# S5 mixer: chunk states joined in pairs, half as many scan steps, loads on two queues

## The chip, the cores and the metric

The kernel runs on one core of a Trainium2 chip. The metric is the device time of one execution in microseconds; of several executions the median counts. The core has five instruction streams that run beside each other and meet only at semaphores: PE (matrix multiply), DVE (VectorE), ACT (ScalarE), POOL (GpSimd) and SP, which here only issues transfers. The transfers (DMA) are carried out by 16 DMA engines that all queues share.

## What is computed

The reference is a two-layer backbone over 512 latent and 256 context tokens of width 1024. Each layer is a mixer and then a sparse mixture of experts. The change touches the mixer of the second layer alone, a bidirectional grouped state-space layer (S5) with a gated output:

```
for di, rev in enumerate((False, True)):
    lam_bar, b_bar, c_mat = ...                       # complex, 64 states for each of 64 groups of 16 channels
    _, h_ctx = s5_scan(u_c, lam_bar, b_bar, c_mat, 0, rev, need_ctx)     # h = lam_bar * h + b_bar u
    yl_d, _  = s5_scan(u,   lam_bar, b_bar, c_mat, h_ctx, rev, True)
    y = y + yl_d
val, gt = split(gelu(y) @ glu_w + glu_b)              # glu_w is 1024 x 2048
x = x + g1 * (val * sigmoid(gt))
```

The scan along the tokens is the serial part. Everything is float32.

## The kernel before

`program` calls, one after the other: `prepare`, the first mixer, the experts of layer 0, `s5_mixer` and the experts of layer 1. Each block ends with a barrier of all engines. The change is inside `s5_mixer` (from L1979 on); its parts, with the names that the steps use:

- **Sizes.** Eight consecutive steps of the sequence (`SL`) are one chunk, so there are `NCC`=32 context chunks and `NCL`=64 latent chunks, `NCK`=96 in all. `VH` holds for each chunk one complex state of 64 groups: 128 partitions x 96 chunks x 2 (real, imaginary) x 64 groups. Partitions 0 to 63 run forwards, 64 to 127 backwards. A block `b` is `GB`=8 groups, and there are `NB`=8 blocks.
- **Input.** SP loads the two halves of the experts' result, `moe_acc`, into `X` (in `XS`) and `X1` (in `ZU`), 96 partitions wide, four pieces of 768 KB of each (L2099). DVE adds the halves (L2251). The norm, the transposes on PE (L2403) and the modulation on DVE and ACT give `U`.
- **V.** 16 steps `hb`, each with one 512 KB load `R` (`s5_r`, SP, L2109; slots are reused once `v_mm` says that the matmuls of an earlier step are done), 8 matrix products (16 records at L2415) and copies out of PSUM into `VH` by ACT (L2198, L2199) and DVE (L2311, L2312).
- **Scan.** DVE alone. Five tree levels over the context chunks (L2329 to L2334) and then `STEPS`=63 serial steps over the latent chunks (L2340 to L2345), four instructions each. `lam[:, level]` holds the factors for a distance of 1, 2, 4, 8, 16 chunks.
- **Beside the scan.** PE works through `for b in range(NB)` at L2435: the products with the Toeplitz blocks `Tb` (L2440, T(b) below) and between them eight products with the halves of the late modulation weights `w` (L1613). The first three halves are loaded by ACT's queue (L2192), the other five by SP (L2115); each is 2 MB. Every `Tb` block is eight transfers of 64 KB into 16 partitions each, issued by GpSimd (L2155), the first two once six V steps are done.
- **After the scan.** DVE (L2351) and ACT (L2203) write the states of a block into `SV`; this memory holds one of the modulation weights too, so DVE first waits for `mod_mm`, the eighth product. PE adds `from_states(b)` (L2454), which needs the weights `s5_w` (1 MB, L2112, L2118, L2131), ACT does the gelu, PE turns it (`turn`, L2465), and ACT and DVE copy it out. Then come the 256 matmuls of the gated product, the GLU (L2485), whose weights are `glu_half(0)` and `glu_half(1)`, 4 MB each (L2124); SP issues the first after T(7) and the context levels.

What holds the order around the change:

```
sp.wait_ge(S['t_mm'], NB)
sp.wait_ge(S['rec'], CTX_OPS + 1)
glu_half(0)
for b in range(NW, NB):
    sp.wait_ge(S['o_mm'], b - NW + 1)
    sp.dma_start(Wb[b % NW], io['s5_w'][:, b]).then_inc(w_in[b % NW], 16)
```

Of the kernel before, what the change touches and what calls it, by code (L numbers as in the profile page):

```python
# [2020 lines left out]
def s5_mixer(nc, io, st):  # L2021
# [7 lines left out]
    with nc.cleanup_on_exit(), ctx:  # L2029
# [3 lines left out]
        def sem(name):  # L2033
# [42 lines left out]
                 "xn_act warm uT_mm u_mul u_done u_act v_mm va_done vd_done powers rec t_mm sf_done sb_done o_mm z_done "  # L2076
# [10 lines left out]
        XN_DVE = 5  # L2087
        CTX_OPS, STEPS = 4 * 5, NCL - 1
# [5 lines left out]

        @block.sync
        def _(sp):
            for j in range(4):
                for part, dst in zip(parts, (X, X1)):
                    sp.dma_start(dst[:, 2 * j:2 * j + 2, :], part.rearrange("(t c) d -> c t d", t=SL)[:, 2 * j:2 * j + 2, :])\  # L2099
                      .then_inc(x_in[j], 16)  # L2100
            for hb in range(NHB):
# [7 lines left out]
                sp.dma_start(Rflat[hb % NR], io['s5_r'][:, hb]).then_inc(r_in[hb % NR], 16)  # L2109
            sp.wait_ge(S['v_mm'], NHB)  # L2110
# [30 lines left out]
        def _(pool):  # L2141
# [8 lines left out]
            pool.wait_ge(S['v_mm'], 6)  # L2150
            for b in range(NB):
                if b >= 2:
                    pool.wait_ge(S['t_mm'], b - 1)
                for s in range(SL):
                    pool.dma_start(Tb[b % 2][s * SI:(s + 1) * SI],  # L2155
                                   io['s5_kt'][b * GB:(b + 1) * GB, 0:SI, (7 - s) * SI:(7 - s) * SI + P]
                                   .rearrange("g j c -> j g c")).then_inc(t_in[b % 2], 16)

        @block.scalar
        def _(act):  # L2160
            for s in range(2):
# [63 lines left out]
            act.wait_ge(S['rec'], CTX_OPS + 4 * STEPS + 1)  # L2225
# [16 lines left out]
        def _(dve):  # L2242
            done = Counter(dve, S['chain'])
            for _ in range(20):
                done(dve.memset(sqr[:, 0, 0, 0:1], 0.0))
                done.wait()
# [45 lines left out]
            for j in range(4):  # L2292
# [11 lines left out]
                for s, c in ((0, slice(0, NCL)), (1, slice(NCL, NCK))):  # L2304
                    dve.tensor_tensor(dst[:, :, :, c], dst[:, :, :, c], vb(2 * s, c.stop - c.start), ALU.add).then_inc(S['u_done'], 2)
            for hb in range(NHB):
# [6 lines left out]
            dve.wait_ge(S['va_done'], 2 * NHB)  # L2313
            dve.wait_ge(S['vd_done'], 2 * NHB)

            dve.wait_ge(S['xres_in'], 16 * 8)
            dve.sem_inc(S['rec'], 1)
            at = 1
            for level in range(5):
# [16 lines left out]
            for q in range(STEPS):  # L2336
                prev, here = VH[:, NCC - 1 + q], VH[:, NCC + q]
                a, b = t1[:, q % 2], t2[:, q % 2]
                dve.wait_ge(S['rec'], at)
                dve.tensor_tensor(a, prev, lam[:, 0, 0], ALU.mult).then_inc(S['rec'], 1)  # L2340
                dve.tensor_tensor(b, prev, lam[:, 0, 1], ALU.mult).then_inc(S['rec'], 1)
# [5 lines left out]
            dve.wait_ge(S['rec'], at)  # L2347

# [10 lines left out]
            for b in range(NB):  # L2359
                states(b)  # L2360
            dve.wait_ge(S['o_mm'], NW)
            for b in range(0, NB, 2):
                turned(b)
# [175 lines left out]
```

## Time and profile before

| | us |
|---|---|
| median of 3 runs | 2533.62 |
| lowest, highest | 2523.18, 2539.66 |
| the profiled execution, its own time | 2531.7 |
| its span in the trace | 2530.0 |
| the second mixer in the trace | 1463.3 to 1787.5 |
| V, first matmul to last copy | 1515.9 to 1558.5 |
| scan on DVE | 1558.5 to 1644.1 |
| states to the start of the GLU | 1644.1 to 1672.4 |
| GLU on PE | 1672.4 to 1782.6 |

Over the whole span PE is busy for 2149.9 us and DVE for 1093.8. The mean granted clock of PE is 0.949 of full speed. Most of the program is the experts, which the change leaves alone. The times of the trace count from the start of the span.

### The profile page before, as it was taken

The page shows a single profiled execution, that of the slowest core. Times are in us where ns is not written, and L with a number is a line of the kernel's source. Part 1 is how long each engine was busy: PE and PEld are TensorE (multiplying, and loading weights), DVE is VectorE, ACT ScalarE, POOL GpSimd, SP SyncE. Part 2 cuts the span into 40 slices and gives each one's busy share as a digit, 9 for nine tenths or more (in the row PEclk, how much of TensorE's full clock was granted, in tenths as well). Part 3 has the DMA queues.
Part 4 walks back from the last instruction along what each step waited for, and adds up shares of the span by engine and source line. Part 5 has one row for each costly group of instructions (what it writes and reads, how often), then busy time and mean ns, then how long its engine had stood idle before and what let it go on. Part 6 is the DMA issues. An engine that isn't in the chain of part 4 may idle for free. (4 is left out here: it accounts for less than half of the span.)

```text
span 2530.0 us, 40010 instructions
## 1 busy us (share of the span) xinstructions
PE 2149.9 (85%) x11733; PEld 1195.4 (47%) x11734; DVE 1093.8 (43%) x2365; ACT 509.4 (20%) x945; POOL 466.2 (18%) x423
## 2 busy tenths in 40 slices
PE   5889999897999999999999817399789999987874
PEld 4665445744544444444444416164444444444442
DVE  8854375924533333333333347932432222222222
ACT  3443233602121111111111033030221111100000
POOL 1000000002022222222222303100112222232322
PEclk8999999997999999999999958699899999999998
DMA  9971002004699999999999588840499999799996
GB/s 358 379 263 46 33 34 83 1 1 154 272 336 355 353 351 360 361 354 354 357 357 337 155 227 266 259 143 0 159 371 379 354 362 359 274 392 366 375 382 219
DMA packets 166453, 666.70 MB, mean 264 GB/s; under 512 B 37666, under 2 KB 40706, under 8 KB 122714
## 3 DMA queue, kind: packets, MB, share of 16 engines
q1 hardware_dynamic: 113314, 564.71, 58.5%
q0 software_dynamic: 38208, 69.04, 11.6%
q10 hardware_dynamic: 14840, 31.76, 3.4%
q8 instruction: 54, 0.88, 0.1%
q14 instruction: 37, 0.30, 0.0%
HBM read 617.29 MB, written 86.09 MB: 278 GB/s over the span
## 5 line engine op out<-in xcount | busy, mean ns | idle before, releaser
L1518 PE MATMUL banks_l<-slotw_l,xTw_l 128*128 128x512 f32 x800 | 358.3, 601 | 27.6 <-issue 27.6
L1529 PE MATMUL banks_l<-slotn_l,xTn_l 128*64 128x256 f32 x2816 | 325.0, 383 | 37.0 <-issue 37.0
L1529 PEld LDWEIGHTS banks_l<-slotn_l,xTn_l 128*64 128x64 f32 x2816 | 211.9, 137 | 181.4 <-issue 107.3
L1518 PEld LDWEIGHTS banks_l<-slotw_l,xTw_l 128*128 128x128 f32 x800 | 148.6, 191 | 239.2 <-issue 239.2
L1568 PE MATMUL banks_l<-slotn_l,late_l 128*64 128x512 f32 x704 | 189.9, 615 | 19.5 <-DVE late_l L1356 17.7
L1547 PE MATMUL banks_l<-slotw_l,late_l 128*128 128x512 f32 x400 | 191.8, 602 | 15.4 <-DVE late_l L1338 15.4
L977 POOL DMA_INDIRECT xgw_l<-moe_h,idxw_l x58 | 60.5, 1043 | 741.4 <-DVE idxw_l L1288 490.1
L1005 POOL DMA_INDIRECT moe_acc<-late_l,idxn_l x88 | 151.2, 1719 | 183.5 <-DMA moe_acc<-late_l,idxn_l 165.5
L1335 DVE TENSOR_TENSOR late_l<-late_l,banks_l 128x256 f32<-128x256 f32 x50 | 21.1, 421 | 240.1 <-ACT late_l L1107 240.1
L556 PE MATMUL ps_a<-W_a,hT_a 128*128 128x512 f32 x288 | 124.1, 592 | 0.0
L1107 ACT ACTIVATE late_l<-banks_l 128x256 f32<-128x256 f32 x50 | 19.2, 384 | 509.6 <-PE banks_l L1518 509.6
L983 POOL DMA_INDIRECT xgn_l<-moe_h,idxn_l x96 | 102.6, 1069 | 94.0 <-DVE idxn_l L1285 66.4
L1270 DVE TENSOR_TENSOR onehotn_l<-iota_slot_l,rank_l 128x512 bf16 (+1 forms) x98 | 79.3, 809 | 87.0 <-issue 87.0
L2485 PE MATMUL ps_s<-UV_s,ZU_s 128*128 128x512 f32 x256 | 110.1, 592 | 0.7 <-ACT ZU_s L2213 0.7
L1112 ACT ACTIVATE late_l<-banks_l 128x128 f32<-128x128 f32 x88 | 24.4, 278 | 419.8 <-PE banks_l L1529 419.8
L937 POOL IOTA slotw_l<- 128x1 f32 x2 | 0.3, 140 | 589.5 <-POOLq L69 428.5
L994 POOL DMA_INDIRECT moe_acc<-yw_l,idxw_l x50 | 79.4, 1588 | 131.6 <-DVE yw_l L1362 131.6
L1547 PEld LDWEIGHTS banks_l<-slotw_l,late_l 128*128 128x128 f32 x400 | 68.5, 191 | 71.3 <-issue 71.3
L1045 ACT ACTIVATE xTw_l<-banks_l 128x512 f32<-128x512 f32 x108 | 64.5, 597 | 153.5 <-PE banks_l L1463 148.7
L1338 DVE COPY late_l<-banks_l 128x256 f32<-128x256 f32 x50 | 21.2, 425 | 160.0 <-PE banks_l L1537 160.0
L1263 DVE TENSOR_TENSOR onehotw_l<-iota_slot_l,rank_l 128x768 bf16 (+1 forms) x60 | 51.9, 865 | 83.7 <-issue 83.7
L556 PEld LDWEIGHTS ps_a<-W_a,hT_a 128*128 128x128 f32 x288 | 54.7, 190 | 67.6 <-issue 67.4
(423 smaller groups left out, 3238.0 us busy)
## 6 DMA issues: line engine op xcount, KB each, us to landing
slotn_l<-in_exp_w_gate SPq DMA_DIRECT2D x88, 1024.0 KB, 7.8
slotn_l<-in_exp_w_up SPq DMA_DIRECT2D x88, 1024.0 KB, 11.3
slotn_l<-in_exp_w_down SPq DMA_DIRECT2D x88, 1024.0 KB, 11.2
slotw_l<-in_exp_w_gate SPq DMA_DIRECT2D x50, 1024.0 KB, 6.9
slotw_l<-in_exp_w_up SPq DMA_DIRECT2D x50, 1024.0 KB, 9.3
slotw_l<-in_exp_w_down SPq DMA_DIRECT2D x50, 1024.0 KB, 12.0
w_p<-in_mod_w SPq DMA_DIRECT2D x12, 2048.0 KB, 14.9
W_a<-in_ar_w_in SPq DMA_DIRECT2D x5, 2048.0 KB, 9.1
```

What stands on the lines that cost most here:

```text
L556: last = pe.matmul(bank(n % 4), hT[:, k, t * P:(t + 1) * P], W[:, c % 2, k, :], start=(k == 0), stop=(k == KD - 1))
L977: pool.indirect_dma_start(xg_w[b % 3][:], None, h_dram, bass.IndirectOffsetOnAxis(idx[0][b][:].bitcast(U32), 0), bounds_check=last_row, oo ...
L983: pool.indirect_dma_start(xg_n[b % 3][:], None, h_half, bass.IndirectOffsetOnAxis(idx[1][b][:].bitcast(U32), 0), bounds_check=last_half, o ...
L994: pool.indirect_dma_start(accs[0], bass.IndirectOffsetOnAxis(idx[0][b][:].bitcast(U32), 0), y_w[b % 2][:], None, bounds_check=last_row, oo ...
L1005: pool.indirect_dma_start(acc_half, bass.IndirectOffsetOnAxis(idx[1][b][:].bitcast(U32), 0), y_n[b % 2], None, bounds_check=last_half, oob ...
L1045: act.activation(xT_w[b % 2][:, 4 * half:4 * half + 4, :], pT_w.rearrange("p (k c) -> p k c", c=P), ACT.Copy).then_inc(W['xT_done'], 1)
L1270: dve.tensor_tensor(onehot[1][:].rearrange("p t (a s) -> p t a s", a=2), where, rank[:, :, bass.ds(e, 1)].rearrange("p t (a o) -> p t a o" ...
L1518: last = pe.matmul(pGU_w, xT_w[b % 2][:, k, :], wgu[0][b % WIDE_RING][:, :, k, :], start=(k == 0), stop=(k == KD - 1))
L1529: last = pe.matmul(pGU_n[H * side:H * side + H, b % 2], xT_n[b % 2][:, k % 4, H * (k // 4):H * (k // 4) + H], w[:, :, k, P * side:P * side ...
L1547: last = pe.matmul(pY_w[:, half * 512:(half + 1) * 512], hidT_w[:, k, :], wd[0][b % WIDE_RING][:, k, half * 512:(half + 1) * 512], start=( ...
L1568: last = pe.matmul(pY_n[H * side:H * side + H, :], hidT_n[:, H * k:H * k + H], w[:, k, side * 512:(side + 1) * 512], start=(k == 0), stop= ...
L2485: last = pe.matmul(ps[:, (2 * (u % 4) + half) * 512:(2 * (u % 4) + half + 1) * 512], zT[:, k, m * P:(m + 1) * P], glu[n][:, k, half, :], s ...
```

## The change

Five edits, all in `s5_mixer`:

1. The first loads are split: SP loads the pieces of `X`, ACT's queue those of `X1`, with the small loads (`vec`, `lam`) after the second piece and the first two `R` loads after the fourth.
2. The Toeplitz blocks are loaded by SP and not by GpSimd: the first two after the last `R`, the others each behind a modulation weight.
3. The first tree level now covers all chunks: `pairs(b)` joins chunks 2n and 2n+1 for n from 0 to 46, block by block. GpSimd does this for `UP_POOL`=3 blocks during V, DVE for the other five after V. The context levels 1 to 4 stay. The serial steps are 31, each over a distance of two chunks.
4. `fill(b)` then computes the 32 even latent chunks that were passed over, on DVE, block by block, before the copy of the block's states; ACT's `states(b)` waits for it.
5. 20 tiny memsets at the start of DVE's stream are gone, and 50 stand ahead of the GLU's evacuation.

```diff
@@ SP
-                for part, dst in zip(parts, (X, X1)):
-                    sp.dma_start(dst[:, 2 * j:2 * j + 2, :], ...).then_inc(x_in[j], 16)
-            for hb in range(NHB):
+                sp.dma_start(X[:, 2 * j:2 * j + 2, :], ...).then_inc(x_in[j], 16)
+            for hb in range(R_ACT, NHB):
...
+            def toeplitz(b):
+                if b >= 2:
+                    sp.wait_ge(S['t_mm'], b - 1)
+                for s in range(SL):
+                    sp.dma_start(Tb[b % 2][s * SI:(s + 1) * SI], ...).then_inc(t_in[b % 2], 16)
+            for b in range(2):
+                toeplitz(b)
             sp.wait_ge(S['v_mm'], NHB)
             for b in range(3):
                 sp.dma_start(Wb[b], io['s5_w'][:, b]).then_inc(w_in[b], 16)
             for n in range(3, LATE):
                 sp.wait_ge(S['mod_mm'], n - 2)
                 sp.dma_start(w[n % 3], mod_weights(...)).then_inc(m_in[n % 3], 16)
+                toeplitz(n - 1)
+            toeplitz(LATE - 1)
@@ GpSimd
-            pool.wait_ge(S['v_mm'], 6)
-            for b in range(NB):
...
+            pool.wait_ge(S['lam_done'], 1)
+            pool.wait_ge(S['xres_in'], 16 * 8)
+            for b in range(UP_POOL):
+                pool.wait_ge(S['va_done'], 4 * (b + 1))
+                pool.wait_ge(S['vd_done'], 4 * (b + 1))
+                pool.tensor_tensor(a, even, factor(0, 0, NPAIR, g), ALU.mult).then_inc(S['pup'], 1)
+                pool.tensor_tensor(c, even, factor(0, 1, NPAIR, g), ALU.mult).then_inc(S['pup'], 1)
+                pool.tensor_tensor(a, a, odd, ALU.add).then_inc(S['pup'], 1)
+                pool.tensor_tensor(odd, a, c[:, :, ::-1, :], ALU.add).then_inc(S['pup'], 1)
@@ ACT
             def states(b):
+                act.wait_ge(S['fill'], 4 * (b + 1))
...
-            act.wait_ge(S['rec'], CTX_OPS + 4 * STEPS + 1)
@@ DVE
+            for b in range(UP_POOL, NB):
+                for stage in range(4):
+                    sweep(b, stage)
+            dve.wait_ge(S['pup'], 4 * UP_POOL)
-            for level in range(5):
+            for level in range(1, 5):
...
-                prev, here = VH[:, NCC - 1 + q], VH[:, NCC + q]
+                prev, here = VH[:, NCC - 1 + 2 * q], VH[:, NCC + 1 + 2 * q]
...
             for b in range(NB):
+                fill(b)
+                dve.wait_ge(S['fill'], 4 * (b + 1))
                 states(b)
```

On SP, from the last `R` loads to the load of `glu_w`, the row of transfers before is this (`Rall_s` and `Wb_s` from `s_r` are R loads, from `s_w` the weights of `from_states`, `ZU_s` and `XS_s` from `in_mod_w` the modulation weights, `UV_s` the GLU's):

```order
L2109 DMA Rall_s<-s_r 128x1024 x2
L2112 DMA Wb_s<-s_w 128x2048 x2
L2112 DMA Rall_s<-s_w 128x2048
L2115 DMA ZU_s<-in_mod_w 128x4x1024 x2
L2115 DMA XS_s<-in_mod_w 128x4x1024
L2118 DMA ZU_s<-s_w 128x2048 x2
L2124 DMA UV_s<-in_s_glu_w 128x8x512 x2
```

And now:

```order
L2134 DMA Rall_s<-s_w 128x2048
L2137 DMA ZU_s<-in_mod_w 128x4x1024
L2126 DMA Tb_s<-s_kt 16x8x128 x8
L2137 DMA ZU_s<-in_mod_w 128x4x1024
L2126 DMA Tb_s<-s_kt 16x8x128 x8
L2137 DMA XS_s<-in_mod_w 128x4x1024
...
L2137 DMA ZU_s<-in_mod_w 128x4x1024
L2126 DMA Tb_s<-s_kt 16x8x128 x16
L2142 DMA ZU_s<-s_w 128x2048 x2
L2148 DMA UV_s<-in_s_glu_w 128x8x512 x2
```

The 64 Toeplitz transfers (`Tb_s`), which stood in GpSimd's stream, now stand in SP's, eight behind each modulation weight; a load behind them in this row is issued after them.

On DVE, behind the last copy of V, before:

```order
L2312 COPY UV_s<-ps_s 64x4x2x32
L2329 TENSOR_TENSOR XS_s<-UV_s,lam_s 128x2048
L2330 TENSOR_TENSOR XS_s<-UV_s,lam_s 128x2048
L2332 TENSOR_TENSOR XS_s<-XS_s,UV_s 128x2048
L2334 TENSOR_TENSOR UV_s<-XS_s 128x16x128
L2329 TENSOR_TENSOR XS_s<-UV_s,lam_s 128x1024
```

And now, the first of five such fours:

```order
L2370 COPY UV_s<-ps_s 64x4x2x32
L2354 TENSOR_TENSOR XS_s<-UV_s,lam_s 128x752
L2356 TENSOR_TENSOR XS_s<-UV_s,lam_s 128x752
L2359 TENSOR_TENSOR XS_s<-XS_s,UV_s 128x752
L2362 TENSOR_TENSOR UV_s<-XS_s 128x47x2x8
```

The four instructions of level 0, 2048 elements each, have gone, and 20 of 752 elements stand there; 12 more of that size are GpSimd's.

On DVE, behind the last serial step, before:

```order
L2343 TENSOR_TENSOR XS_s<-XS_s,UV_s 128x128
L2345 TENSOR_TENSOR UV_s<-XS_s 128x128
L2351 COPY XS_s<-UV_s 64x2x512 x8
```

And now:

```order
L2406 TENSOR_TENSOR UV_s<-XS_s 128x128
L2416 TENSOR_TENSOR Rall_s<-UV_s,lam_s 128x512
L2417 TENSOR_TENSOR Rall_s<-UV_s,lam_s 128x512
L2419 TENSOR_TENSOR Rall_s<-Rall_s,UV_s 128x512
L2421 TENSOR_TENSOR UV_s<-Rall_s 128x32x2x8
L2425 COPY XS_s<-UV_s 64x2x512
```

The eight copies of states stood together; now each has the four instructions of its `fill` ahead of it, eight times over.

## Rows read from the trace of the kernel before

**Rows 1.** The page of the profile, its head
```profile
span 2530.0 us, 40010 instructions
```

**Rows 2.** Timeline of DVE: start, busy, line, tile, idle time before it in brackets
```profile
1493.59 2.35 DVE L2251 TENSOR_TENSOR XS_s<-XS_s,ZU_s 96x1024 f32<-96x1024 f32 x2 [2.21 <-DMA ZU_s<-moe_acc]
...
1524.81 1.05 DVE L2311 COPY UV_s<-ps_s 64x512 f32<-64x512 f32 x1 [0.31 <-PE ps_s L2415]
...
1537.32 1.04 DVE L2311 COPY UV_s<-ps_s 64x512 f32<-64x512 f32 x1 [0.31 <-PE ps_s L2415]
...
1556.86 1.01 DVE L2311 COPY UV_s<-ps_s 64x512 f32<-64x512 f32 x1 [0.30 <-PE ps_s L2415]
...
1558.48 2.29 DVE L2329 TENSOR_TENSOR XS_s<-UV_s,lam_s 128x2048 f32<-128x2048 f32 x1 [0.17 <-DVEq L2317]
...
1567.54 1.22 DVE L2329 TENSOR_TENSOR XS_s<-UV_s,lam_s 128x1024 f32<-128x1024 f32 x1
1568.68 1.22 DVE L2330 TENSOR_TENSOR XS_s<-UV_s,lam_s 128x1024 f32<-128x1024 f32 x1
1569.81 1.22 DVE L2332 TENSOR_TENSOR XS_s<-XS_s,UV_s 128x1024 f32<-128x1024 f32 x1
1571.07 1.22 DVE L2334 TENSOR_TENSOR UV_s<-XS_s 128x1024 f32<-128x1024 f32 x1
...
1577.62 0.29 DVE L2340 TENSOR_TENSOR XS_s<-UV_s,lam_s 128x128 f32<-128x128 f32 x1
...
1644.13 10.07 DVE L2351 COPY XS_s<-UV_s 64x1024 f32<-64x1024 f32 x8
```

**Rows 3.** Timeline of PE, the same columns
```profile
1531.76 5.52 PE L2415 MATMUL ps_s<-UV_s,Rall_s 128*128 128x96 f32 x48
...
1617.39 1.91 PE L1613 MATMUL ps_s<-ZU_s,cT 128*2 128x256 f32 x32 [1.47 <-DMA ZU_s<-in_mod_w]
1621.00 1.97 PE L2440 MATMUL ps_s<-Tb_s,UV_s 128*64 128x128 f32 x32 [1.70 <-ACT x L2220]
1630.01 1.97 PE L2440 MATMUL ps_s<-Tb_s,UV_s 128*64 128x128 f32 x16 [7.04 <-DMA Tb_s<-s_kt]
1646.16 5.11 PE L2454 MATMUL ps_s<-Wb_s,XS_s 128*64 128x128 f32 x64 [14.18 <-ACT XS_s L2203]
...
1667.74 1.97 PE L2454 MATMUL ps_s<-Rall_s,XS_s 128*64 128x128 f32 x32
...
1672.42 110.13 PE L2485 MATMUL ps_s<-UV_s,ZU_s 128*128 128x512 f32 x256 [0.70 <-ACT ZU_s L2213]
```

**Rows 4.** Stretches: PE, PEld, DVE, ACT, POOL busy; PE clock, DMA share, GB/s
```profile
1475.00:1493.00 18.00, 0.76 (x5) 0.60 (x5) 9.70 (x28) 6.09 (x12) 0.00 (x0) 0.50 1.03 243
1515.00:1530.00 15.00, 14.07 (x97) 14.07 (x98) 8.27 (x12) 7.41 (x10) 0.00 (x0) 0.74 1.02 410
1539.00:1549.00 10.00, 4.71 (x36) 4.20 (x34) 4.31 (x6) 4.32 (x6) 0.00 (x0) 0.88 1.03 205
1567.00:1604.00 37.00, 14.44 (x160) 7.06 (x160) 34.98 (x117) 1.50 (x4) 13.63 (x27) 0.68 1.04 234
```

**Rows 5.** DMA queues of 1567 to 1604: packets, MB, share; issues: KB each, us to landing
```profile
q1 hardware_dynamic: 1535, 6.19, 75.0%
q0 software_dynamic: 1180, 2.43, 28.1%
...
Tb_s<-s_kt POOLq DMA_DIRECT2D x27, 64.0 KB, 9.1
```

**Rows 6.** Timeline of SP: the last two R loads
```profile
1533.74 2.11 SPq L2109 DMA_DIRECT2D Rall_s<-s_r x2
```

**Rows 7.** Groups by line and shape: the one GpSimd sum of two tensors
```profile
L1722 POOL TENSOR_TENSOR Dd_p<-Dd_p,ident 128x1024 f32<-128x1024 f32 x1 | 2.4, 2370 | 12.8 <-DMA Dd_p<-in_s_d 12.8
```

**Rows 8.** Timeline of ACT: one copy of a block's states
```profile
1651.63 1.97 ACT L2203 ACTIVATE XS_s<-UV_s 64x1024 f32<-64x1024 f32 x1
```

**Rows 9.** DMA issues of 1633 to 1646: KB each, us to landing
```profile
UV_s<-in_s_glu_w SPq DMA_DIRECT2D x1, 2048.0 KB, 12.9
```

More of the change, by code:

```diff
@@ L2093, in s5_mixer, with pairs, scratch, factor @@
         LATE = 2 * len(MOD_LATE)
+        def pairs(b):
+            g = slice(b * GB, (b + 1) * GB)
+            return VH[:, 0:NCK - 2:2, :, g], VH[:, 1:NCK - 2:2, :, g]
+        def scratch(j):
+            return XS[:, j * NPAIR * 2 * GB:(j + 1) * NPAIR * 2 * GB].rearrange("p (n a g) -> p n a g", a=2, g=GB)
+        def factor(level, which, n, g):
+            return lam[:, level, which, :, g].rearrange("p (o a) g -> p o a g", o=1).to_broadcast([P, n, 2, GB])
         @block.sync
@@ L2164, in _ @@
             act.dma_start(lam[:, 0].rearrange("p a b g -> p (a b g)"), io['s5_l8']).then_inc(S['l8_in'], 16)
+            for j in range(2, 4):
+                act.dma_start(X1[:, 2 * j:2 * j + 2, :], parts[1].rearrange("(t c) d -> c t d", t=SL)[:, 2 * j:2 * j + 2, :])\
+                   .then_inc(x_in[j], 16)
+            for hb in range(R_ACT):
+                act.dma_start(Rflat[hb], io['s5_r'][:, hb]).then_inc(r_in[hb], 16)
             act.wait_ge(S['bias_zero'], 1)
@@ L2243, in _ @@
             done = Counter(dve, S['chain'])
-            for _ in range(20):
-                done(dve.memset(sqr[:, 0, 0, 0:1], 0.0))
-                done.wait()
             def sums(j):
@@ L2278, in _ @@
                 squared(level)
+            dve.sem_inc(S['lam_done'], 1)
             sums(3)
@@ L2305, in _, with sweep @@
                     dve.tensor_tensor(dst[:, :, :, c], dst[:, :, :, c], vb(2 * s, c.stop - c.start), ALU.add).then_inc(S['u_done'], 2)
+            def sweep(b, stage):
+                even, odd = pairs(b)
+                g = slice(b * GB, (b + 1) * GB)
+                a, c = scratch(0), scratch(1)
+                n = 4 * (b - UP_POOL)
+                if stage == 0:
+                    if n:
+                        dve.wait_ge(S['up'], n)
+                    dve.wait_ge(S['va_done'], 4 * (b + 1))
+                    dve.wait_ge(S['vd_done'], 4 * (b + 1))
+                    dve.tensor_tensor(a, even, factor(0, 0, NPAIR, g), ALU.mult).then_inc(S['up'], 1)
+                if stage == 1:
+                    dve.tensor_tensor(c, even, factor(0, 1, NPAIR, g), ALU.mult).then_inc(S['up'], 1)
+                if stage == 2:
+                    dve.wait_ge(S['up'], n + 1)
+                    dve.tensor_tensor(a, a, odd, ALU.add).then_inc(S['up'], 1)
+                if stage == 3:
+                    dve.wait_ge(S['up'], n + 3)
+                    dve.tensor_tensor(odd, a, c[:, :, ::-1, :], ALU.add).then_inc(S['up'], 1)
             for hb in range(NHB):
@@ L2347, in _, with fill @@
             dve.wait_ge(S['rec'], at)
+            def fill(b):
+                g = slice(b * GB, (b + 1) * GB)
+                prev, here = VH[:, NCC - 1:NCK - 2:2, :, g], VH[:, NCC:NCK - 1:2, :, g]
+                a, c = (Rall[:, WN + j * 512:WN + (j + 1) * 512].rearrange("p (n a g) -> p n a g", a=2, g=GB) for j in range(2))
+                if b:
+                    dve.wait_ge(S['fill'], 4 * b)
+                dve.tensor_tensor(a, prev, factor(0, 0, NFILL, g), ALU.mult).then_inc(S['fill'], 1)
+                dve.tensor_tensor(c, prev, factor(0, 1, NFILL, g), ALU.mult).then_inc(S['fill'], 1)
+                dve.wait_ge(S['fill'], 4 * b + 1)
+                dve.tensor_tensor(a, a, here, ALU.add).then_inc(S['fill'], 1)
+                dve.wait_ge(S['fill'], 4 * b + 3)
+                dve.tensor_tensor(here, a, c[:, :, ::-1, :], ALU.add).then_inc(S['fill'], 1)
             def states(b):
@@ L2363, in _ @@
                 turned(b)
+            for _ in range(50):
+                done(dve.memset(sqr[:, 0, 0, 0:1], 0.0))
+                done.wait()
             dve.wait_ge(S['gb_in'], 32)
```

38 lines of the change are left out of this document (23 added, 15 removed).

## The prediction, made before the changed kernel ran

> **What bounds the kernel now.** I read the page first: its span is 2530.0 us [rows 1], and the execution's own time is 2531.7 (1.7 lie outside). The change touches only the second mixer, so everything ahead of 1463.3 and behind the GLU should only shift. I then read the mixer engine by engine in time, asking at each place which engine waits for nothing.
>
> At the start all waits are for the input: DVE's last sum of the input starts at 1493.59 after a wait for the DMA [rows 2], with the DMA engines full (share 1.03) at only 243 GB/s [rows 4]. From there norm, transposes and modulation take until V starts.
>
> V is paced by PE as long as its R loads are there: DVE's copies of a step start every (1537.32 - 1524.81) / 7 = 1.79 us [rows 2], and PE needs 5.52 us for three steps, 1.84 each, without idle time [rows 3]. Its last six steps are slower: from 1537.32 the last copy starts only at 1556.86 [rows 2], 19.5 us in place of 6 x 1.79 = 10.7. In this time the DMA engines are full at 205 GB/s, where the same R and modulation loads ran at 410 before the Toeplitz loads joined them [rows 4].
>
> Then DVE works without a gap: tree from 1558.48, 63 steps from 1577.62 to 1644.13, 85.65 us in all [rows 2]. PE ends the modulation at 1617.39 + 1.91 = 1619.3 and T(7) at 1632 and then waits 14.18 us for the states [rows 3]. So DVE is the bound from 1558 to 1644, and what PE and the DMAs do beside it is hidden. From 1644.13 to the GLU's start at 1672.42 are 28.3 us [rows 2, 3], paced by ACT's copy of a block's states at 1.97 us plus its gelu [rows 8], then by PE. The GLU is 110.13 us of gapless PE [rows 3] and doesn't change; the 50 memsets on DVE lie beside its first quarter.
>
> **Prices of the new instructions.** At 1024 elements a DVE instruction starts 1.14 us after one that it doesn't wait for, and 1.26 after one that it does (1567.54 to 1568.68, 1569.81 to 1571.07) [rows 2]. From 1.22 us busy at 1024 and 2.29 at 2048 one element costs 1.04 ns. That leaves 0.07 and 0.19 us on top. For 752 elements: 0.86 and 0.98; for 512: 0.61 and 0.73. Both groups of four have two starts of each kind: 3.66 us for a pair sweep of a block, 2.66 for a fill.
>
> These new instructions read and write runs of only 8 elements at a stride. No row has that shape. Lower bound: the 1.04 ns of the tree, whose runs are 64 or 128 long. Upper bound: the V copy, whose every element is strided, 1.04 us for 512 elements, 2.0 ns each. I take 1.04, since the serial steps and the tree run at it and a run of 8 is nearer to a run than to single elements. The upper end would cost 0.9 ns x 752 x 20 = 13.5 us in the sweeps and 0.9 x 512 x 32 = 14.7 us in the fills.
>
> GpSimd's one sum of two tensors took 2.37 us for 1024 elements [rows 7], so 1.74 for 752; with a wait each some 1.9, 7.5 a block. Block 0 is there about 1524.6 (two V steps), so three blocks end near 1547. Even at double the price they end at 1570, when DVE is just through its own five. I cost them at nothing. The Trainium skill says ("SBUF — State Buffer", Who interferes with whom) that a DVE instruction with two SBUF inputs and a GpSimd one that reads SBUF block each other. No row of before shows the two side by side. By that rule nothing is lost in V, where DVE's copies have one input, from PSUM, and only a late GpSimd would cost something.
>
> **Part by part.**
>
> *Input on two queues.* The engines are already full while one queue has all the loads [rows 4], so I take 0. Bounds: 1 us later (the small loads now stand among the large ones), and 5 us earlier if two queues let the engines move 6.3 MB at 300 GB/s and not at 243. The Trainium skill speaks against a gain ("DMA: Bandwidth & Descriptors", Issuing engines are not separate DMA queues): issuing from several engines saves only the time of issuing. That by itself gives 0 too; the 410 GB/s of 1515 to 1530, with ACT's modulation loads and SP's R loads both under way [rows 4], neither bear it out nor speak against it for loads 96 partitions wide.
>
> *V.* Without Toeplitz traffic the six late steps go at 1.79: V ends at 1537.32 + 10.7 + 1.7 = 1549.7 and not at 1558.5, **-8.8**. The last two R loads are issued at 1533.74 [rows 6] and the Toeplitz loads stand behind them in the same queue. Bounds: -8.8 and 0 (if the R loads are late for another reason).
>
> *The serial chain.* Level 0 goes: 1567.54 - 1558.48 = -9.06. Steps cost 66.51 / 63 = 1.056; 32 fewer are -33.8. Five sweeps add 5 x 3.66 = +18.3. Sum **-24.6**: the steps end at 1549.7 + 85.65 - 24.6 = 1610.8.
>
> *Is the cover still there?* DVE now waits for the eighth modulation product, earlier than before by 33 us, and behind a queue that carries the Toeplitz blocks too. A Toeplitz block writes only 16 partitions at a time. In 37 us q1 moved 6.19 MB and q0 2.43 MB [rows 5]. At 410 GB/s the 6.19 MB need 15.1 us; the 2.43 MB took the other 21.9, or 111 GB/s: 4.7 us for a block of 0.52 MB. I assume that this price is the same on SP's queue. R15 has landed by about 1541, T(0) and T(1) by 1551. Then 3 MB of `s5_w` and five modulation weights, 13.6 MB, need 33.2 us, and T(2) to T(5) 18.8: 1603. Two us to landing and some three of matmul: 1608. That is 3 us ahead of 1610.8, so it costs nothing, but narrowly. Before, T(5) started 1.7 us after the last modulation product, and T(7) ended 11 us after that [rows 3]: 1620.7 now, at which SP issues `glu_half(0)` and PE can take states.
>
> *Fill and states.* DVE's block is a fill, 2.66, and its copy, 10.07 / 8 = 1.26: 3.92 us. The last fill ends at 1610.8 + 8 x 3.92 - 1.26 = 1640.9, ACT's copy behind it at 1642.9. On the other side, the GLU's first half needs 13 us from 1620.7 [rows 9] and the last three `s5_w` blocks stand behind it: 3.1 MB, 7.7 us, 1.7 to landing: 1643.1. The two agree. From the last block's matmuls to the GLU were 1672.42 - 1667.74 = 4.7 us [rows 3]. The GLU starts at 1643.1 + 4.7 = 1647.8. From the end of the steps that is 37.0 us in place of 28.3, **+8.7**.
>
> **Sum.** 0 - 8.8 - 24.6 + 8.7 = -24.7: the profiled execution would take 2531.7 - 24.7 = 2507.0. The median of the runs lies 1.9 above that execution, so 2508.9 is forecast, 1.0% less. About 1% is what a measurement of this kernel can tell from no change.
>
> **The rivals.**
>
> *Two queues do help the input.* Against it: share 1.03 with one queue. For it: 243 GB/s is far below 410, so the engines wait for something inside each packet, and a second queue may fill that. 5 us more: 2504.
>
> *Toeplitz blocks are dearer in the common queue.* Before, single 64 KB transfers took 9.1 us to land [rows 5] beside others; now eight of them stand in front of each modulation weight and nothing overtakes. At 6.3 us a block the last modulation product is 1608 + 6 x 1.6 = 1618, T(7) ends at 1633, and the GLU starts 27 us behind that (glu, weights, last block) at 1660: 2521.
>
> *Slow strides.* If the short runs cost 2.0 ns per element, 13.5 + 14.7 = 28 us come on top, less the 3 or so that the waits for the weights absorb: 2534, no change. Against it: every tree instruction, also with the reversed operand, has the same 1.04 ns.
>
> *Slower than before.* SP's queue as the bound: if a Toeplitz block costs 10 us there (the landing times of before taken as the price), the six that count up to the last product add 32 us, the last two 10 more; T(7) ends at 1663 and the GLU starts at 1690, 18 later than before: 2552. It decides from about 7 us a block, where T(7) ends at 1645 = 1672.4 - 27. Against it: the 111 GB/s above, which holds while both queues have work.
>
> PE's clock belongs to all of them: the first 64 matmuls after a pause took 5.11 us where 32 take 1.97 [rows 3], so a PE that starves between blocks may start the GLU slow, up to 2 us.
>
> **How the numbers follow.** Forecast 0.55, better input 0.12, dearer Toeplitz 0.17, slow strides 0.09, slower 0.07. The forecast's own range is 2500 to 2516 (V from -8.8 to -4, clock and landing up to 4 us, input 1 or 2, runs 0.2% apart). With the input case and the larger part of the third: 2496 to 2524, which leaves slow strides and slower out. Faster by over 1% means below 2508.3: just under half of the forecast and nearly all of the input case, some room for noise, 0.45. Slower by over 1%: 0.07. The rest, 0.48, is within 1%.
>
> **What would show it.** Right: DVE's last V copy starts near 1548, 20 instructions of 752 elements at 0.94 us busy, steps that end near 1611, no wait of DVE for PE ahead of the first fill, a GLU start near 1648, GpSimd through before 1550. Wrong: idle time of DVE behind the steps, released by the modulation's matmuls; PE waiting for `Tb` or `Wb` beyond 1643; 752-element instructions of more than 1.1 us; DMA rates during V that stay near 200 GB/s with no Toeplitz load in flight; an input that lands well ahead of 1493.6.

## The result, and the profile after

| | before | after |
|---|---|---|
| median of the runs, us | 2533.62 (2523.18 to 2539.66) | 2514.33 (2506.68 to 2516.99) |
| ratio, 95% interval | 1 | 0.9928 [0.9915, 0.9941] |
| span of the profiled execution, us | 2530.0 | 2512.6 |

The changed kernel is 0.7% faster. The forecast was 2508.9 with a range of 2496 to 2524: the direction is right and the time lies inside, but the gain is 17.4 us between the profiled spans (19.3 between the medians) where 24.7 were forecast.

For the whole document I cut each profiled execution at the same places: the second mixer's first load, the first V matmul, the start of DVE's first instruction behind the last V copy (the scan begins), the start of its first instruction behind the last serial step, and the GLU's first matmul (line "to GLU", counted from the first load). "Rest" is from there to the end of the span, mostly the experts of layer 1.

| us | before | after | difference | forecast |
|---|---|---|---|---|
| first load, from the span's start | 1463.30 | 1464.24 | +0.9 | 0 |
| input: to the first V matmul | 52.63 | 56.09 | +3.5 | 0 |
| V | 42.55 | 32.97 | -9.6 | -8.8 |
| scan (tree or pairs, steps) | 85.65 | 61.18 | -24.5 | -24.6 |
| tail (fills, states, first half of GLU's input) | 28.29 | 39.07 | +10.8 | +8.7 |
| to GLU, the sum of the four | 209.12 | 189.31 | -19.8 | -24.7 |
| rest | 857.58 | 859.05 | +1.5 | 0 |

Two of four terms came out within 1 us, the input and the tail are 3.5 and 2.1 dearer. The first row lies in code that the change doesn't touch, and both it and the last are of the size by which executions differ (the last row is 853.9 to 861.7 in the eleven profiles here that aren't slow there).

The head of the page and its row on the engines:

```profile
span 2512.6 us, 39980 instructions
## 1 busy us (share of the span) xinstructions
PE 2152.9 (86%) x11733; PEld 1200.1 (48%) x11734; DVE 1094.5 (44%) x2315; ACT 510.5 (20%) x945; POOL 454.7 (18%) x371
```

The timeline of DVE, with start, busy time, line, tiles and, in brackets, the idle time before it, answers to [rows 2]:

```profile
1486.73 0.25 DVE L2302 SCALAR_TENSOR_TENSOR vec_s<-vec_s 64x16 f32<-64x16 f32 x2 [10.73 <-DMA vec_s<-in_norm_g]
...
1487.92 2.35 DVE L2288 TENSOR_TENSOR XS_s<-XS_s,ZU_s 96x1024 f32<-96x1024 f32 x2
...
1497.99 2.36 DVE L2288 TENSOR_TENSOR XS_s<-XS_s,ZU_s 96x1024 f32<-96x1024 f32 x2
...
1551.82 1.02 DVE L2369 COPY UV_s<-ps_s 64x512 f32<-64x512 f32 x1 [0.30 <-PE ps_s L2494]
...
1553.30 0.94 DVE L2354 TENSOR_TENSOR XS_s<-UV_s,lam_s 128x752 f32<-128x752 f32 x1
1554.16 0.93 DVE L2356 TENSOR_TENSOR XS_s<-UV_s,lam_s 128x752 f32<-128x752 f32 x1
1555.01 0.93 DVE L2359 TENSOR_TENSOR XS_s<-XS_s,UV_s 128x752 f32<-128x752 f32 x1
1555.97 0.94 DVE L2362 TENSOR_TENSOR UV_s<-XS_s 128x752 f32<-128x752 f32 x1
...
1614.48 0.69 DVE L2416 TENSOR_TENSOR Rall_s<-UV_s,lam_s 128x512 f32<-128x512 f32 x1
...
1652.60 6.21 DVE L2441 MEMSET sqr_s<- 128x1 f32 x50
```

Three things are to be seen. DVE's last sum of the input starts at 1497.99, 33.75 us after the mixer's first load; before it was 30.29 [rows 2]. The second sum could start only after a wait of 10.73 us for the small vectors, which stand ahead of it in DVE's program. And the pair sweeps' instructions have just the price that was taken for them: 0.93 or 0.94 us busy, starts 0.85 to 0.96 apart. A run of 8 elements at a stride costs no more than a run of 128.

The timeline of PE in the tail answers to [rows 3]:

```profile
1605.61 3.59 PE L1613 MATMUL ps_s<-ZU_s,cT 128*2 128x256 f32 x32 [6.40 <-DMA ZU_s<-in_mod_w]
...
1618.72 1.97 PE L2519 MATMUL ps_s<-Tb_s,UV_s 128*64 128x128 f32 x16 [4.14 <-DMA Tb_s<-s_kt]
...
1644.80 1.97 PE L2533 MATMUL ps_s<-Wb_s,XS_s 128*64 128x128 f32 x32
...
1647.79 1.15 PE L2544 MATMUL ps_s<-ident_s,ZU_s 64*64 64x64 f32 x32 [1.03 <-ACT ZU_s L2249]
1648.87 1.97 PE L2533 MATMUL ps_s<-Rall_s,XS_s 128*64 128x128 f32 x32
...
1653.55 110.13 PE L2564 MATMUL ps_s<-UV_s,ZU_s 128*128 128x512 f32 x256 [0.70 <-ACT ZU_s L2254]
```

The modulation's last product ends at 1609.2, 5.3 us ahead of the steps' end at 1614.48, and DVE has no idle time there: the cover that the prediction asked about holds. T(7) ends at 1620.7 (by chance the very number of the forecast: the mixer began 0.9 us later and its input took 3.5 us more). The GLU starts at 1653.55 where 1647.8 were forecast, and takes the 110.13 us of before.

The stretches (busy time of PE, PEld, DVE, ACT and POOL, then PE's granted clock, DMA share, GB/s) answer to [rows 4]:

```profile
1475.00:1498.00 23.00, 0.76 (x5) 0.61 (x5) 10.50 (x29) 8.27 (x14) 0.00 (x0) 0.50 1.04 268
1520.00:1535.00 15.00, 14.67 (x108) 14.67 (x108) 8.72 (x13) 8.48 (x12) 6.39 (x4) 0.80 1.02 403
1540.00:1550.00 10.00, 10.00 (x92) 10.00 (x92) 8.29 (x12) 8.33 (x12) 9.67 (x6) 1.00 1.10 300
1551.00:1604.00 53.00, 26.09 (x344) 13.57 (x342) 50.47 (x125) 6.47 (x16) 0.00 (x0) 0.77 1.00 307
```

At the end of V the DMA engines now move 300 GB/s where it was 205, and PE is busy in all 10 us where it was in 4.71 [rows 4]. The combined queue of the scan moves 307 GB/s, and a Toeplitz transfer in it takes 8.0 us to land, by the row of the DMA issues of that stretch (KB each, us from issue to landing), against 9.1 in [rows 5]:

```profile
Tb_s<-s_kt SPq DMA_DIRECT2D x40, 64.0 KB, 8.0
```

### The profile page after: what moved, and what is told of

Its sections match the earlier page's. It is cut to its first block and busy times, and to the rows that moved or that the text cites. A ratio compares the mean times of both kernels' runs of the same rounds, so it can differ in the third digit from the quotient of the medians.

```text
span 2512.6 us, 39980 instructions
## 1 busy us (share of the span) xinstructions
PE 2152.9 (86%) x11733; PEld 1200.1 (48%) x11734; DVE 1094.5 (44%) x2315; ACT 510.5 (20%) x945; POOL 454.7 (18%) x371
## 5 line engine op out<-in xcount | busy, mean ns | idle before, releaser
L1263 DVE TENSOR_TENSOR onehotw_l<-iota_slot_l,rank_l 128x768 bf16 (+1 forms) x60 | 51.9, 865 | 84.6 <-issue 84.6
```

## The experiments

The theories at the start: the V term is the Toeplitz loads and nothing else; the 3.5 us of the input come from splitting it over two queues (rival: from the small loads' place alone); the 2.1 us of the tail are an order on ACT (rival: the fills themselves). Two results in between gave a fourth question, the rest of the program. Each ratio below is against executions of before that were taken along with that kernel; their median was between 2529.1 and 2533.6 us, so ratios compare better than medians.

### V: the Toeplitz loads alone

Before, with only the Toeplitz transfers moved to SP, as the change has them:

```diff
 SP
+for b in range(2): toeplitz(b)        # behind the last R load
 ...
     sp.dma_start(w[n % 3], mod_weights(...))
+    toeplitz(n - 1)
 GpSimd
-for b in range(NB): ... pool.dma_start(Tb[b % 2]...)
```

> The kernel before with edit 2 alone: the Toeplitz blocks on SP's queue, the scan of 63 steps unchanged. My theory: V, from its first matmul to the tree's first instruction, takes 33 us in place of 42.6, the scan 85.7 as before, the tail 28.3 as before; the whole is 9 to 9.6 us faster than before, about 2524. Rival (the shorter V of the changed kernel comes from the input order or the GpSimd work in place of its transfers): V stays above 38 us.

Measured: V 42.55 to 33.07 us, scan 85.63 and tail 28.23 as before, to GLU 200.28 (-8.8); 2518.98 us, ratio 0.9950 [0.9933, 0.9966]. So V's term stands by itself, and as it is in a kernel that has nothing else of the change, it is shown to be the Toeplitz loads. The edit changes two things of them at once, their place (behind the last R loads) and their queue (q0, software_dynamic, became q1, hardware_dynamic); no run tells these apart. The total fell by more than 8.8 us: the profiled execution began its mixer 3.6 us earlier, in unchanged code, and single executions of one kernel lie 10 to 16 us apart. That is why the mixer's own cuts are used below and the medians only beside them.

### The input: one queue, small loads first, R loads behind

```diff
 # one_queue
-XN_DVE, R_ACT = 5, 2
+XN_DVE, R_ACT = 5, 0
 SP:  -parts[0] pieces only     +both parts of each piece, as before
 ACT: -X1 pieces, -R(0), R(1)
```

> The changed kernel with edit 1 undone: all input pieces and the R loads on SP again, the small loads first on ACT's queue. In the trace the first V matmul comes 52.6 us after the mixer's first load before the change and 56.1 us in the changed kernel. Theory A (the small loads and the R loads that overtake in the other queue cost 3.5 us): the distance falls back to 52.6, and the kernel is 3.5 us faster than the changed one, about 2511. Theory B (the late input comes from something else, such as GpSimd's or the DVE's other work at the start): it stays at 56.

```diff
 # small_first, ACT's queue
-X1 pieces 0, 1;  vec, norm_g, lam;  X1 pieces 2, 3;  R(0), R(1)
+vec, norm_g, lam;  X1 pieces 0 to 3;  R(0), R(1)
```

> The changed kernel, still on two queues, with the small loads (vec, lam) ahead of all pieces of X1 on ACT's queue. Theory A1 (what costs is that DVE waits for the small loads, 10.7 us, and then comes late to its sums): the wait for vec goes, and the first V matmul falls to 52.6 us behind the first load. Theory A2 (what costs is that R loads 2 and 3 on SP's queue share the engines with the last pieces of X1): the wait for vec goes, but the last sum still starts 3 us late, and the first V matmul stays near 55 to 56. Theory C (two queues as such are of use once the small loads are out of the way): under 51.

```diff
 # r_behind: R(0) to R(3) all on ACT's queue, none on SP's ahead of the input's end
-XN_DVE, R_ACT = 5, 2
+XN_DVE, R_ACT = 5, 4
```

> The changed kernel, on two queues, with all of the first four R loads on ACT's queue behind the pieces of X1, so that none stands on SP's queue where it can pass them. Theory A2 (the overtaking R loads, 1 MB, delay the last pieces of X1): the last sum of the input starts about 30.5 us behind the first load in place of 33.75, and the first V matmul at 52.5. Theory A3 (the small loads take the turns of ACT's queue, and pieces of X1 fall behind those of X on SP's queue; the engines then work on X alone and on nothing else when X1 is late, or on X1 alone at the end): the total of 6.3 MB is still moved at the same rate, so the last sum again comes at 30.5, but the second sum stays late at 22 to 24. Theory A4 (two queues of 96-partition loads move less per us than one): the last sum stays at 33 or later although nothing overtakes.

Measured, in us from the mixer's first load:

| | DVE's four sums of the input start | V starts | to GLU | median, ratio |
|---|---|---|---|---|
| before | 9.63, 17.15, 23.73, 30.29 | 52.63 | 209.12 | 2533.62 |
| after | 9.40, 23.68, 29.27, 33.75 | 56.09 | 189.31 | 2514.33, 0.9928 |
| one_queue | 8.91, 16.04, 23.05, 29.61 | 51.96 | 185.19 | 2506.89, 0.9901 [0.9884, 0.9917] |
| small_first | 20.00, 24.86, 29.24, 33.73 | 56.08 | 189.99 | 2510.90, 0.9913 [0.9897, 0.9930] |
| r_behind | 9.04, 22.62, 27.00, 31.49 | 53.83 | 187.71 | 2513.24, 0.9934 [0.9917, 0.9951] |

With one queue the input is as it was, V starts 4.1 us earlier than in after, and all of it arrives at the GLU (-4.1). The medians lean the same way (the intervals overlap only at an edge, 0.9917 and 0.9915), but they don't prove it: best3 below, with one queue too, has 0.9921. The DMA rows of the first 37 us of the mixer say why. After:

```profile
DMA packets 2777, 8.60 MB, mean 232 GB/s; under 512 B 588, under 2 KB 716, under 8 KB 2776
q1 hardware_dynamic: 1120, 4.19, 47.2%
q10 hardware_dynamic: 1656, 4.40, 46.2%
...
Rall_s<-s_r SPq DMA_DIRECT2D x1, 512.0 KB, 22.6
Wb_s<-s_r SPq DMA_DIRECT2D x1, 512.0 KB, 26.1
...
vec_s<-in_norm_g ACTq DMA_DIRECT2D x1, 4.0 KB, 20.2
```

one_queue, the same stretch:

```profile
DMA packets 2940, 9.16 MB, mean 247 GB/s; under 512 B 615, under 2 KB 743, under 8 KB 2939
q1 hardware_dynamic: 2403, 8.95, 92.9%
q10 hardware_dynamic: 536, 0.20, 3.1%
...
vec_s<-in_norm_g ACTq DMA_DIRECT2D x1, 4.0 KB, 9.5
```

And the stretch from 1470 to 1490 in both (columns as above), with the engines full: first after, then one_queue.

```profile
1470.00:1490.00 20.00, 0.76 (x5) 0.61 (x5) 5.45 (x11) 4.49 (x7) 0.00 (x0) 0.50 1.04 250
1470.00:1490.00 20.00, 0.77 (x5) 0.61 (x5) 10.39 (x24) 6.12 (x11) 0.00 (x0) 0.50 1.04 252
```

The engines share themselves evenly between two queues (47 and 46%) and move no more: 250 GB/s with two queues, 252 with one. (That the whole 37 us have 232 and 247 is no slower rate: in after hardly anything is left to load when this stretch ends.) What changes is the order. The 4 KB vector lands 20.2 us after its issue and not 9.5, because in after it stands behind two pieces of 768 KB; with it in front (small_first) it takes 10.1 on two queues also. SP's queue is through its half of the input sooner and goes on with two R loads, which nobody needs for 20 us: issued at 1466.3 and 1466.8 they land at 1488.9 and 1492.9, while ACT's half of the input is still under way until about 1498. The Trainium skill has the first half of this ("DMA: Bandwidth & Descriptors", Issuing engines are not separate DMA queues): more issuing engines bring no bandwidth. The runs agree with that (250 and 252 GB/s); that it costs some us they show beyond it.

Of the parts, small_first clears the small loads' place: with them in front the first sum comes 10.6 us later, and the last at the same 33.7. r_behind takes R(2) and R(3) from SP's queue: its last sum starts 2.3 us earlier than in after. But the scatter has to be seen beside this: with just after's input code, act_lead2, no_fill and no_pad (below) had their last sum at 32.79, 31.85 and 32.33, and V at 55.1, 54.2 and 54.7. Eight profiles with one queue, before's among them, start V between 51.9 and 53.5, 52.6 in the mean; four with after's code between 54.2 and 56.1, 55.0 in the mean. So the split itself costs some 2.5 us, after's own profile shows 1 more, and the R loads' share is anything from 0.4 to 2.3. The second sum stays late in all kernels with a split (22 to 25 us); r_behind came out between its theories (a last sum at 30.5, or at 33 and later), and how the cost divides further isn't settled.

### The tail: ACT's order, and the fills

```diff
 # act_lead2
-for b in range(3): states(b)
+for b in range(2): states(b)
 for b in range(NB):
     gelu(b)
+    if b + 2 < NB: states(b + 2)
     if b >= NW: turned(2 * (b - NW) + 1)
-    if b + 3 < NB: states(b + 3)
```

> The changed kernel with ACT's copies of the states two blocks ahead of its gelu, not three. Theory (in the changed kernel the gelu of block 5 stands behind the last copy of states, which waits for the last fill, and PE then waits 1 us for it ahead of the last block's matmuls): the tail from the end of the serial steps to the GLU falls from 39.1 to 37.5 us. Rival (the tail is set by DVE's 4.02 us a block and the last chain alone): it stays at 39.1. A lead of two could also make ACT late for earlier blocks: then over 39.5.

```diff
 # no_fill: the 32 even latent chunks are left unfilled
-fill(b)
-dve.wait_ge(S['fill'], 4 * (b + 1))      # DVE, and ACT's wait for it
+act.wait_ge(S['rec'], CTX_OPS + 4 * STEPS + 1)      # ACT, once, ahead of its states
```

> The changed kernel without fill: the 32 even latent chunks are left as V wrote them. Theory (the fills, 8 x 2.7 us on DVE, are what the tail costs until T(7) and the weights take over): the steps end as before at 150.2, T(7) ends at 156.5, PE needs 26 us from there and the last s5_w blocks stand behind glu_w; the tail is 32 to 34 us in place of 39.1. Rival F (fills are the whole of it): 28.3, as before the change. Rival G (the fills hide under ACT's copies and PE): 38 to 39.

| | scan | tail | T(7) ends | to GLU | median, ratio |
|---|---|---|---|---|---|
| after | 61.18 | 39.07 | 156.5 | 189.31 | 2514.33, 0.9928 |
| act_lead2 | 61.23 | 37.56 | 156.2 | 187.28 | 2511.11, 0.9912 [0.9893, 0.9931] |
| no_fill | 61.23 | 35.47 | 152.3 | 183.00 | 2541.11, 1.0051 [1.0036, 1.0066] |

After has PE wait 1.03 us at 1647.79 for ACT's gelu (L2249), which stands in ACT's program behind `states(7)`, and that waits for DVE's last fill. With the states one block later in the order the tail is 1.5 us shorter, as the theory has it: of the 2.1 us by which the forecast missed the tail, 1.5 are this order; the rest is near what a pace of 4.02 us for a block in place of 3.92 makes over eight blocks (0.8, an estimate).

Without the fills 8 x 2.66 = 21.3 us of DVE's work go, and the tail falls by only 3.6 (to 35.5; the theory had 32 to 34). What is next in line is in PE's timeline of no_fill:

```profile
1613.92 1.97 PE L2517 MATMUL ps_s<-Tb_s,UV_s 128*64 128x128 f32 x16 [4.03 <-DMA Tb_s<-s_kt]
...
1634.44 3.48 PE L2531 MATMUL ps_s<-Wb_s,XS_s 128*64 128x128 f32 x32 [4.39 <-DMA Wb_s<-s_w]
```

First T(7), then the `s5_w` blocks behind the GLU's first half in SP's queue, as the prediction had put it ("the two agree"). So with the order on ACT mended, cheaper fills could bring some 2 us more, by estimate (37.6 - 35.5). But the whole kernel became 27 us slower than after, all of it behind the GLU: rest 888.11 in place of 859.05. Its unfilled chunks change the routing (832 wide expert matmuls, not 800), so this number alone proves nothing; it was a first hint.

### Both gains together, and more blocks for GpSimd

```diff
 # best3 = one_queue + act_lead2;  pool5 = best3 and
-UP_POOL = 3
+UP_POOL = 5
```

> The changed kernel with edit 1 undone and ACT two blocks ahead. If the two gains add, from the first load to the GLU it takes 185.2 - 1.6 = 183.6 us (before 209.1, changed 189.3), and the kernel is 25.5 us faster than before, ratio 0.990. Rival (T(7) on PE, which ends at 151.1 in the run with one queue, or the s5_w loads behind glu_w set the end by then): 184.5 to 185.5.

> As best3, with five blocks of pair joins on GpSimd and three on DVE, so that GpSimd's last two blocks lie beside DVE's three. Theory D (they don't hinder each other enough to matter): from the first DVE pair instruction to the end of the serial steps 53.9 us in place of 61.2; then DVE waits for the eighth modulation product (139.3) or PE for T(7) (151), and the mixer to the GLU takes 177 to 180. Theory E (two-input DVE instructions and GpSimd's lock each other out for whole instructions): GpSimd's instructions stretch beyond 2.5 us and DVE waits for pup, 62 to 68 us.

best3: V starts at 52.33, tail 37.53, to GLU 184.76, 4.6 us ahead of after. If the gains added it was to be 183.6; 184.5 to 185.5 was the rival's range (T(7) or the weights take over). But the rival isn't the reason: the tail is as short as in act_lead2 (37.56). What is missing against 183.6 is V, at 33.7 against 33.0, and a start of V 0.4 us behind one_queue's, both within what the profiles scatter (V is 32.1 to 33.7 without early Toeplitz loads). Its profiled span was 2500.0, the shortest of all, its median 2508.65 (0.9921 [0.9907, 0.9934]). That beats before surely; from after and from one_queue the medians don't separate it, since each is known to some 0.15% (4 us).

pool5: scan 63.15 and not less than 61.2, since GpSimd's last two blocks now lie beside DVE's pair sweeps. DVE's timeline:

```profile
1554.92 2.51 DVE L2347 TENSOR_TENSOR XS_s<-UV_s,lam_s 128x752 f32<-128x752 f32 x1
...
1567.10 2.50 DVE L2349 TENSOR_TENSOR XS_s<-UV_s,lam_s 128x752 f32<-128x752 f32 x1
1569.52 0.93 DVE L2352 TENSOR_TENSOR XS_s<-XS_s,UV_s 128x752 f32<-128x752 f32 x1
```

and GpSimd's:

```profile
1554.85 1.79 POOL L2188 TENSOR_TENSOR XS_s<-XS_s,UV_s 128x752 f32<-128x752 f32 x1
...
1563.91 2.46 POOL L2188 TENSOR_TENSOR XS_s<-XS_s,UV_s 128x752 f32<-128x752 f32 x1
```

DVE's 0.94 us become 2.5 while GpSimd works, GpSimd's 1.79 become 2.46, and DVE's are 0.93 again as soon as GpSimd has ended. The Trainium skill says of such a pair that the two block each other ("SBUF — State Buffer", Who interferes with whom). The rows come near to taking turns: in each 2.43 us one instruction of either engine ends, where DVE's 0.91 and GpSimd's 1.8 one after the other would take 2.7. Whether an engine waits inside its 2.5 us or works more slowly, the profile doesn't show. In the 14.6 us from 1554.92 DVE ended six instructions and GpSimd some six; DVE alone, at one per 0.91 us, ends sixteen. The pair did less than DVE by itself. In after GpSimd's three blocks, from 1528.53 to 1550.22, lie beside DVE's copies from PSUM, which took at most 1.12 us in place of 1.04: three blocks are better than five, and the reason is this, not GpSimd's speed. Four blocks weren't run.

And again the rest was far longer: 894.03 us, the median 2546.96 (1.0064 [1.0049, 1.0079]), slower than before. This time the data are the same.

### What the rest depends on

The rows of both slow kernels have one thing in common, loads of instructions during the experts (packets of 8 KB on queue q14, from 1790 to 2500): 9 in after, 10 in one_queue, 11 in before, but 45 in pool5 and 43 in no_fill. Both have fewer DVE instructions ahead of the experts' loops than after. The only work on DVE that has no result of its own there are the 50 memsets, which the forecast put at nothing. Four kernels ask whether it is the number of instructions ahead of the loop:

```diff
 # no_pad: after without the 50 memsets
 # pool5_pad: pool5 with 60 memsets in place of 50
 # before_no_pad: before without its 20 memsets
-for _ in range(20): done(dve.memset(sqr[...], 0.0)); done.wait()
 # before_pad120: before with 60, and 60 more ahead of the GLU's copies
```

> The changed kernel without the 50 memsets. Seen so far: two kernels with fewer DVE instructions ahead of the experts of layer 1 (10 and 32 fewer than the changed one) take 888 to 894 us from the GLU's start to the end in place of 859, with 43 to 45 instruction loads in that stretch in place of 9. Theory P (the memsets place the experts' loop on DVE in the program's instruction memory, and 50 fewer put it where it must be loaded again in each round): the mixer up to the GLU takes 189 us as before, the rest 885 to 900, over 30 instruction loads; the kernel takes 2540 to 2555, slower than before the change. Rival Q (the memsets do nothing, and those two kernels were slow for reasons of their own, changed data and GpSimd's contention): rest 859, total 2513.

> The kernel pool5 with 60 memsets in place of 50, which gives DVE as many instructions as the changed kernel has. Theory P: the mixer to the GLU stays at 186.6, the rest falls from 894 to 855 to 862 us, instruction loads from 45 to about 10, the kernel from 2547 to about 2508. Rival Q (GpSimd's five blocks or something that they leave behind slow the experts): it stays at 2547.

> The kernel before without its 20 memsets. Theory P: the loop is then 25 instructions behind where it is in the changed kernel, inside the range that is known to be good (0 to 46 behind): nothing changes, 2530, about 10 instruction loads. Rival R (fewer memsets are bad by themselves, for instance because they keep DVE awake or order something): slower by 10 us or more.

> The kernel before with 60 memsets in place of 20 at the start of DVE's part and 60 more ahead of the GLU's evacuation, both beside longer waits (at 0.12 us each 7.3 and 7.4 us, where DVE waits 9.6 and 14). The loop then stands 147 instructions behind its place in the changed kernel. Theory P with a window of two pages of 256 instructions (the skill's page on the runtime, Instruction fetch mechanics): the window that has the loop of the changed kernel at its very front ends 512 on, the loop of some 390 instructions no longer fits in it, so experts slower by 20 to 40 us and over 30 instruction loads: 2550 to 2570. Rival S (only too few instructions are bad): 2530.

| | DVE instructions (page) | q14 loads, 1790 to 2500 | rest, us | median, ratio |
|---|---|---|---|---|
| no_pad | 2265 | 47 | 876.8 | 2526.11, 0.9978 [0.9963, 0.9992] |
| pool5 | 2307 | 45 | 894.0 | 2546.96, 1.0064 |
| after | 2315 | 9 | 859.1 | 2514.33, 0.9928 |
| pool5_pad | 2317 | 10 | 855.2 | 2509.18, 0.9916 [0.9897, 0.9935] |
| before_no_pad | 2345 | 11 | 856.5 | 2529.97, 1.0002 [0.9986, 1.0017] |
| before | 2365 | 11 | 857.6 | 2533.62 |
| before_pad120 | 2465 | 11 | 856.5 | 2529.31, 0.9992 [0.9977, 1.0007] |

Ten more memsets take 38 us off pool5, and 50 fewer add 17.7 us to the rest of after; these two pairs differ by memsets alone. before_no_pad has none at all and isn't slow, so memsets as such aren't needed. For no_pad the theory was too high: 885 to 900 us for the rest and a kernel slower than before, where 876.8 came, and a kernel 0.2% faster than before. The mixer has no part in it: to the GLU it is 188.44 us in no_pad and 189.31 in after. The waits of DVE between 1790 and 2500 (line, what was waited for: us in total, times, longest) and the instruction queue's row (loads, MB, share) show the place. After:

```profile
DVE late_l L1346 <- ACT late_l L1112: 85.7, 32, 4.6
...
DVE late_l L1346 <- issue: 5.9, 2, 3.0
...
q14 instruction: 9, 0.07, 0.0%
```

no_pad:

```profile
DVE late_l L1346 <- ACT late_l L1112: 63.6, 28, 3.0
...
DVE late_l L1346 <- issue: 33.6, 6, 6.6
...
q14 instruction: 47, 0.39, 0.2%
```

pool5:

```profile
DVE late_l L1346 <- issue: 51.2, 7, 10.5
...
q14 instruction: 45, 0.37, 0.1%
```

One round of its loop lasts some 60 us, and the long wait comes once in each, here in DVE's timeline:

```profile
2209.85 0.29 DVE L1346 TENSOR_TENSOR late_l<-late_l,banks_l 128x128 f32<-128x128 f32 x1 [10.46 <-issue]
...
2270.88 0.29 DVE L1346 TENSOR_TENSOR late_l<-late_l,banks_l 128x128 f32<-128x128 f32 x1 [10.21 <-issue]
```

A wait on "issue" has nothing in the profile that ends it; at L1346 before has none of them and after two of at most 3.0 us, 5.9 together; the slow kernels have six or seven, up to 10.5 us long, 32 to 51 us together. They come with the loads of instructions: between 2200 and 2480 q14 has 24 loads in pool5, no_pad and no_fill each, and not one in the kernels that aren't slow. GpSimd, which gathers the experts' tokens by DVE's indices, then waits 161.6 us for them where it waited 31.2. The waits of GpSimd in no_pad and in after, from 1790 to 2500:

```profile
POOL xgn_l L983 <- DVE idxn_l L1285: 161.6, 35, 9.9
```

```profile
POOL xgn_l L983 <- DVE idxn_l L1285: 31.2, 11, 5.3
```

So a part of the experts' loop on DVE is fetched again in each round (24 loads in 280 us, five a round), or isn't, depending on how many instructions stand ahead of it. That the loads are DVE's own is read from their coming with its waits; the queue's row doesn't say it. The Trainium skill describes such a mechanism ("Runtime: NRT & Kernel Launch", Instruction fetch mechanics: a taken branch out of the window of loaded pages forces a load). The runs agree with it in kind. As a formula for where the limit lies it failed in my hands: by it before_pad120 was to be slower, and it is not, with 11 loads. Shown is only this: with the same loop, kernels with 2265, 2283 and 2307 executed DVE instructions are slow and those with 2315 to 2465 are not (the page counts what ran, so this stands in for the loop's place), and between pool5 and pool5_pad 10 memsets, each with its wait, make the step. What sets it, and whether an upper limit exists, stays open.

## Why the prediction was partly right

**V, -8.8: right** (measured -9.6), and by its own reason, as toeplitz_alone has it with nothing else changed (-9.5).

**The serial chain, -24.6: right** (-24.5). The per-instruction price, 1.04 ns an element with 0.07 or 0.19 us on top, carried over to 752 and 512 elements in short runs. The rival of slow strides, 28 us, is refuted by the 0.94 us rows.

**The cover of the modulation: right.** The last product was to end 3 us ahead of the steps, and ended 5.3 ahead. With that fall the rivals of a dearer Toeplitz block and of SP's queue as the bound: T(7) ended at 1620.7, not at 1633 or 1663. (The rival's threshold of about 7 us a block doesn't follow from its own sum: T(7) at 1645 is 24.3 us later than forecast, which over eight blocks makes 4.7 + 3.0 = 7.7.)

**GpSimd's pairs, nothing: right,** for the reason the prediction gave as secondary: they lie beside copies with one input from PSUM. It had gone on to say that double the price would cost nothing either, as they would end when DVE is through its own five. pool5 shows that this is not how it goes: beside DVE's sweeps GpSimd makes DVE pay.

**Input, 0: the step that failed.** "The engines are already full while one queue has all the loads, so I take 0", with 1 us later as the far bound. The premise is right and the conclusion too short: full engines mean that a second queue can't help, but not that it is harmless. It changes who is served first: 1 MB of R loads went ahead of the last of X1. The term measured +3.5 in this profile, some 2.5 in the mean of the kernels. To bound it I should have asked what each queue does when it is through its own half. SP's goes on with R loads, as its program says.

**Tail, +8.7: mis-sized.** It measured +10.8; 1.5 of the 2.1 us are ACT's order (`gelu` behind `states`), which I had not walked through for the last blocks. The 4.7 us from the last block's matmuls to the GLU were right (1648.87 to 1653.55), but those matmuls came late.

**The memsets, nothing: right where they stand and wrong for the program.** In their place, 1652.6 to 1658.8 beside the GLU's first quarter, they are hidden. But after without them is 2526.11 us: the change would have gained 0.2% and not 0.7%. The prediction took this part for idle padding and never asked what it keeps in place. It came out near the forecast because the memsets were there.

The sum: -24.7 forecast, +3.5 input, -0.8 V, +0.1 scan, +2.1 tail gives -19.8 to the GLU; +0.9 ahead and +1.5 behind give the -17.4 of the spans.

## What to carry to other kernels

When the DMA engines are full, a second issuing queue only deals the bandwidth out anew: list for each queue what stands ahead of and behind the loads that are waited for. A serial chain on one engine can be priced from its own rows to a few tenths of a microsecond; the misses come from the places where three engines hand over blocks, so walk the order of every engine through the last two blocks. And after any edit that changes the number of instructions ahead of a long loop, look first at the instruction queue's loads and at "issue" waits inside the loop: 10 memsets were worth 38 us here, twice what the whole change gained.

## What was unexpected of the hardware

- The position of a loop in an engine's program decides 17 to 35 us of 859: 45 to 47 loads of instructions in place of 9 to 11, single waits up to 10.5 us.
- Two SBUF inputs on DVE and on GpSimd at once: 752 elements 0.94 to 2.5 us on DVE, 1.79 to 2.46 us on GpSimd.
- The same 6.3 MB of input on two queues instead of one: the same 250 GB/s, shared 47 to 46%, and yet an input that ends 2.5 us later in the mean, in part because loads that are needed later go ahead of it.
